# Five feed-forward networks by block products: the operand T4 summed by VectorE into another buffer, and a new order of some steps

## The chip, the cores and the metric

One core of one Trainium2 chip runs the kernel. The metric is the device time of one execution in microseconds (us); smaller is better.

## The reference

A block of attention, pooling, memory attention and a feed-forward network is followed by a second block of four more feed-forward networks, a gated convolution and a differential attention. There are 256 tokens of 1024 features, all in float32. What the change touches are the five feed-forward networks (FFN 0 to 4). Cut to what matters:

```
hn = rmsnorm(h, g_ffn)
gu = hn @ w_gate_up                                # (256, 1024) @ (1024, 5632)
act = silu(gu[..., :2816]) * gu[..., 2816:]
h = h + act @ w_down                               # (256, 2816) @ (2816, 1024)
# FFN 1 to 4 (second block):
h = h + 0.5 * rmsnorm(swiglu(rmsnorm(h, g[0]), w_gu, w_down), g[1])
```

## The kernel before

**Numbers.** Each float32 operand of a large product is split into a high part (a rounded copy, made by ScalarE, ACT in the profile) and a low part (operand minus high part, made by VectorE, DVE). TensorE (PE) then runs three matmuls per tile: low x by high w, high x by low w, high x by high w (lines 1959 to 1961 for the wide products, 2414 to 2416 for the down products). A piece of weights of 128 partitions x 2048 numbers is a *unit*. Units have running numbers; ACT writes the high part of a unit to `whi` (line 686 from a loaded buffer, line 975 from a block), DVE the low part to `wlo` (line 1235). Both have three places in rotation, and ACT may write unit u only when PE has used unit u-3 (`hi_free`). PE starts a unit when the semaphore `w_lo` says that its low part is written.

**Blocks.** Of the gate and up weights of an FFN, column groups of 512 + 256 are treated in three steps (`PAIRS`, p = 0, 1, 2). In a step, four blocks B11, B12, B21, B22 of the weights are multiplied by seven products P1 to P7 instead of eight, from sums of blocks (T1 = B11 + B12, T2 = T1 + B22, T3 = B12 + B22, T4 = T2 + B21) and sums of x (`xsum`; the high part is line 1011, the low part line 1688). T1 and T2 are made by DVE (`weight_sum`, line 1251). T3 and T4 are made by a DMA from GpSimd (POOL) that adds the weights in HBM to what stands in SBUF (`add_block`, lines 548 and 554): T3 in the place of B12 (`Z[:, 1, :]`), T4 in the place of T2 (`VD`). So T4 can only start when P6, which uses T2, has its low part written. B11 stands in `Z[:, 0, :]`, B21 in `QT`, B22 in `nat`, T1 in `KT`.

**Order.** All order is written out by hand, once for each engine's program, and engines meet only at semaphores. PE's order in the first step (p = 0) of an FFN is: turn the activations of the first group (line 2439), P1, down product Da, turn, P5, down product Dn, P6, P3, P7, P2, P4, wide product Na, turns, Nb. In the later steps it is P1, Da, turn, P5, P6, Db, P3, P7, Dn, P2, P4, Na, Nb. DVE's order in the first step before the change:

```
                block("P1", 0)
                weights("Da", 0)
                act_out(0)
                ... (ylo: low part of the x sums) ... act_of(1) ... block("P5")
                (T2, in FFN 0, 2 and 4)   weights("Dn")   act_out(1)
                block("P6") block("P3") block("P7") block("P2") result(0) result(1) block("P4")
```

`act_out(d)` is the high part (ACT, line 1002) and the low part (DVE, line 1676) of turned activations, and down product d waits for it. `act_of` makes activations of a group (DVE, line 1645). `result` combines products (DVE, lines 1656, 1658, 1660). `row_stat` on POOL makes the scale of a row's norm (lines 591, 592).

**Loads.** SyncE (SP) issues all plain loads in one order (a unit's load is line 378, a block's load line 392), each behind a wait on `w_lo`. A block for the next step is loaded when the products of this step that read its place have their low part: B11 after P1, B22 after P3, B12 after P7, B21 after P2. The first blocks of FFN 2 are loaded after the four units N0a, N0b, N1a, N1b.

**Before FFN 2** DVE splits the units of the convolution's last product and N0a and N0b (`split_at(*range(U_COUT + 2, U_COUT + 6))`), then updates h (lines 1322, 1327), and PE turns h (line 1953).

Of the kernel before, what the change touches and what calls it, by code (L numbers as in the profile page):

```python
# [24 lines left out]
ALU = mybir.AluOpType  # L25
# [8 lines left out]
HALF = 512  # L34
# [100 lines left out]
def build(nc, a, out):  # L135
# [5 lines left out]
    with ctx:  # L141
# [29 lines left out]
        def act_parts(d):  # L171
# [59 lines left out]
              "T3": WB["B12"]}  # L231
        WT["T4"] = WT["T2"]
# [52 lines left out]
        t3_in, t4_in = sem("block_B22_added_to_B12"), sem("block_B21_added_to_T2")  # L285
# [85 lines left out]
        def _(sp):  # L371
# [22 lines left out]
            def ffn(f, w_gu, w_dn, first_blocks=None, next_gu=None):  # L394
# [28 lines left out]
                up("N0b", 0)  # L423
                up("N1a", 0)
# [5 lines left out]
                if f in (0, 2):  # L430
# [3 lines left out]
                first_block("B12")  # L434
                first_block("B22")
# [5 lines left out]
                for p in range(PAIRS):  # L441
                    if p:
                        up("Na", p)
                        up("Nb", p)
                    next_block("B11", "P1", p)
                    next_block("B22", "P3", p)
                    next_block("B12", "P7", p)
                    down("Da", p + 1)
                    next_block("B21", "P2", p)
                    down("Db", p + 1)  # L450
                    down("Dn", p + 1)
# [49 lines left out]
        def _(pool):  # L501
# [38 lines left out]
            def add_block(f, p, w_gu, before_t4=None):  # L540
# [5 lines left out]
                pool.wait_ge(t_ok, 2 * n + 1)  # L546
                for i in (0, 2):
                    pool.dma_start(r[:, i:i + 2, :], gu[:, 4 + i:6 + i, col:col + HALF], accum_op=ALU.add).then_inc(t3_in, 16)
                if before_t4:
                    before_t4()  # L550
                r = WT["T4"].rearrange("p (k c) -> p k c", k=4)
                pool.wait_ge(w_lo, U_FFN[f] + OP["P6", p] - 1)
                for i in (0, 2):
                    pool.dma_start(r[:, i:i + 2, :], gu[:, 4 + i:6 + i, col - FF:col - FF + HALF], accum_op=ALU.add)\
                        .then_inc(t4_in, 16)
# [67 lines left out]
            add_block(1, 0, a["ffn_w_gu_2"][0, 0], lambda: row_stat("h3"))  # L623
# [5 lines left out]
            for n, g in enumerate((2, 4)):  # L629

                pool.wait_ge(ev_a, EV_CIN + g + 1)
                pool.wait_ge(ev_d, EV_CIN + g + 1)
                pool.tensor_tensor(conv_places[g - 1], conv_places[g - 1], conv_places[g], ALU.mult).then_inc(conv_p, 1)
            row_stat("y1")
            post_gain(2, 0, 5)
            row_stat("h5")
            for p in range(PAIRS):
                add_block(2, p, a["ffn_w_gu_2"][0, 1])
            def stats_before_ffn3():
                row_stat("y2")  # L640
                post_gain(3, 1, 1)
                row_stat("h6")

            add_block(3, 0, a["ffn_w_gu_2"][1, 0], stats_before_ffn3)
# [25 lines left out]
        def _(act):  # L670
# [288 lines left out]
            def ffn(f, stat, reader, gain, k0=0, kv=False):  # L959
# [8 lines left out]
                def block(name, p):  # L968

                    u, n = u0 + OP[name, p], PAIRS * f + p  # L970
                    src = OPERAND[name]
                    ready = {"T1": (t_ok, 2 * n + 1), "T2": (t_ok, 2 * n + 2), "T3": (t3_in, 32 * (n + 1)), "T4": (t4_in, 32 * (n + 1))}
# [36 lines left out]
                weights("Da", 0)  # L1009
                act.wait_ge(sx_ok, f + 1)  # L1010
                act.activation(yhi[:, :, :], xsum, ACT.Copy).then_inc(sx_hi, 1)
                act_out(0)
# [210 lines left out]
        def _(dve):  # L1223
# [18 lines left out]
            def weight_sum(i, n):  # L1242

                out, a_name, b_in_name = {1: ("T1", "B11", "B12"), 2: ("T2", "T1", "B22")}[i]
                dve.wait_ge(b_in[b_in_name], 32 * (n + 1))
                if i == 1:
                    dve.wait_ge(b_in["B11"], 32 * (n + 1))
                else:
                    dve.wait_ge(t_ok, 2 * n + 1)
                src = WT[a_name] if i == 2 else WB[a_name]  # L1250
# [371 lines left out]
            def ffn(f, stat, reader, gain, update=lambda t: None, late_split=None, kv=False):  # L1622
                u0 = U_FFN[f]
                if f:
                    turned(reader, lambda k: gain + k, u0, update, late_split,
                           (lambda: None) if f % 2 else lambda: weight_sum(1, PAIRS * f))
# [175 lines left out]
            split_at(*range(U_COUT + 2, U_COUT + 6))  # L1802
# [972 lines left out]
```

## Time and profile before

| | us |
|---|---|
| median of 3 runs | 1286.18 |
| lowest and highest | 1285.98, 1287.18 |
| the profiled execution, its own time | 1285.98 |
| span of the profile (first to last instruction) | 1284.2 |
| PE busy | 1265.7 |
| DVE busy | 971.6 |
| ACT busy | 761.7 |
| POOL busy | 187.0 |

The span is the time from the first to the last instruction on the core. The profiled execution is one of the runs, and its own time is 1.8 us more than its span. Busy time of PE is the union of its matmuls as modelled. Back to back, wide matmuls start 0.227 us apart, while each is shown with some 0.39 us, so the idle time shown before a matmul is about 0.15 us less than what its start is late.

### The profile page before, as it was taken

The page shows a single profiled execution, that of the slowest core. Times are in us where ns is not written, and L with a number is a line of the kernel's source. Part 1 is how long each engine was busy: PE and PEld are TensorE (multiplying, and loading weights), DVE is VectorE, ACT ScalarE, POOL GpSimd, SP SyncE. Part 2 cuts the span into 40 slices and gives each one's busy share as a digit, 9 for nine tenths or more (in the row PEclk, how much of TensorE's full clock was granted, in tenths as well). Part 3 has the DMA queues.
Part 4 walks back from the last instruction along what each step waited for, and adds up shares of the span by engine and source line. Part 5 has one row for each costly group of instructions (what it writes and reads, how often), then busy time and mean ns, then how long its engine had stood idle before and what let it go on. Part 6 is the DMA issues. An engine that isn't in the chain of part 4 may idle for free.

```text
span 1284.2 us, 15428 instructions
## 1 busy us (share of the span) xinstructions
PE 1265.7 (99%) x5957; PEld 1040.3 (81%) x5957; DVE 971.6 (76%) x997; ACT 761.7 (59%) x963; POOL 187.0 (15%) x206
## 2 busy tenths in 40 slices
PE   9999999999999999999999999999999999999998
PEld 7888887888888888788778888878888877778886
DVE  6766688787788777766888778887877568987874
ACT  6675575556466555645665555665656567665562
POOL 6141130100120010100401001210101001301000
PEclk9999999999999999999999999999999999999999
DMA  9534498878749774554988888488755535878842
GB/s 332 169 99 164 134 288 260 224 231 279 212 133 284 251 184 165 183 197 164 315 225 223 270 257 263 148 243 264 175 170 179 184 113 161 276 239 221 265 121 76
DMA packets 149112, 267.86 MB, mean 209 GB/s; under 512 B 8704, under 2 KB 60088, under 8 KB 149040
## 3 DMA queue, kind: packets, MB, share of 16 engines
q1 hardware_dynamic: 130432, 229.67, 51.4%
q0 software_dynamic: 18160, 36.10, 15.8%
q8 instruction: 47, 0.77, 0.2%
q10 hardware_dynamic: 448, 1.12, 0.2%
q14 instruction: 25, 0.20, 0.0%
HBM read 265.81 MB, written 1.05 MB: 208 GB/s over the span
## 4 chain that ended last, share of the span: by engine, by line
PE 81%; DVE 9%; DMA 4%; ACT 3%; POOL 2%; issue 1%; DVEq 0%; ACTq 0%
PE B L1959 15%; PE B L1961 15%; PE B L1960 15%; PE B L2416 6%; PE B L2414 6%; PE B L2415 6%; DVE w_lo L1235 4%; PE T L1959 3%; PE T L1961 3%; PE T L1960 3%; DMA VD<-in_ffn_w_gu 3%; PE T L2439 2%; ACT w_hi L975 1%; DMA VD<-in_w_gate_up 1%; POOL row_var L591 1%
## 5 line engine op out<-in xcount | busy, mean ns | idle before, releaser
L1235 DVE TENSOR_TENSOR w_lo<-w_raw,w_hi 128x2048 fp32r<-128x2048 f32 x149 | 342.0, 2296 | 145.3 <-ACT w_hi L686 145.2
L686 ACT ACTIVATE w_hi<-w_raw 128x2048 fp32r<-128x2048 f32 x149 | 285.0, 1916 | 136.4 <-PE B L2416 96.2
L1959 PE MATMUL B<-w_hi,xt_lo 128*128 128x512 f32 x732 | 292.0, 399 | 4.7 <-DVE xt_lo L1260 2.2
L1961 PE MATMUL B<-w_hi,xt_hi 128*128 128x512 f32 x732 | 285.9, 391 | 0.0
L1960 PE MATMUL B<-w_lo,xt_hi 128*128 128x512 f32 x732 | 285.5, 390 | 0.0
L2414 PE MATMUL B<-w_hi,act_lo 128*128 128x512 f32 x440 | 172.3, 392 | 1.1 <-DVE act_lo L1676 1.1
L2416 PE MATMUL B<-w_hi,act_hi 128*128 128x512 f32 x440 | 171.4, 390 | 0.0
L2415 PE MATMUL B<-w_lo,act_hi 128*128 128x512 f32 x440 | 171.3, 389 | 0.0
L1959 PEld LDWEIGHTS B<-w_hi,xt_lo 128*128 128x128 f32 x732 | 137.5, 188 | 38.5 <-issue 6.2
L1961 PEld LDWEIGHTS B<-w_hi,xt_hi 128*128 128x128 f32 x732 | 137.4, 188 | 29.3
L1960 PEld LDWEIGHTS B<-w_lo,xt_hi 128*128 128x128 f32 x732 | 137.6, 188 | 26.1
L2414 PEld LDWEIGHTS B<-w_hi,act_lo 128*128 128x128 f32 x440 | 82.6, 188 | 19.1 <-DVE w_lo L1235 2.3
L2416 PEld LDWEIGHTS B<-w_hi,act_hi 128*128 128x128 f32 x440 | 82.6, 188 | 17.3
L2415 PEld LDWEIGHTS B<-w_lo,act_hi 128*128 128x128 f32 x440 | 82.6, 188 | 16.9
L1959 PE MATMUL B<-w_hi,mem_T_lo 128*128 128x512 f32 x216 | 87.8, 406 | 0.0
L1961 PE MATMUL B<-w_hi,mem_T_hi 128*128 128x512 f32 x216 | 84.5, 391 | 0.0
L1960 PE MATMUL B<-w_lo,mem_T_hi 128*128 128x512 f32 x216 | 84.2, 390 | 0.0
L1235 DVE TENSOR_TENSOR w_lo<-Z,w_hi 128x2048 fp32r<-128x2048 f32 x30 | 68.6, 2287 | 19.8 <-ACT w_hi L975 19.8
L591 POOL TENSOR_SCALAR row_var<-row_squares 128x1 f32<-128x1 f32 x32 | 32.8, 1024 | 345.9 <-ACT junk L708 345.0
L1002 ACT ACTIVATE act_hi<-T 128x512 fp32r<-128x512 f32 x55 | 31.1, 593 | 84.7 <-PE T L2439 84.7
L1235 DVE TENSOR_TENSOR w_lo<-VD,w_hi 128x2048 fp32r<-128x2048 f32 x30 | 68.5, 2285 | 4.1 <-ACT w_hi L975 4.0
L975 ACT ACTIVATE w_hi<-Z 128x2048 fp32r<-128x2048 f32 x30 | 57.4, 1913 | 20.6 <-PE B L2416 17.4
(313 smaller groups left out, 2004.2 us busy)
## 6 DMA issues: line engine op xcount, KB each, us to landing
w_raw<-in_ffn_w_down SPq DMA_DIRECT2D x88, 512.0 KB, 4.8
w_raw<-in_ffn_w_gu SPq DMA_DIRECT2D x80, 512.0 KB, 5.2
Z<-in_ffn_w_gu SPq DMA_DIRECT2D x48, 512.0 KB, 7.5
nat<-in_ffn_w_gu SPq DMA_DIRECT2D x24, 512.0 KB, 8.7
QT<-in_ffn_w_gu SPq DMA_DIRECT2D x24, 512.0 KB, 7.5
Z<-in_ffn_w_gu POOLq DMA_DIRECT2D x24, 512.0 KB, 7.7
VD<-in_ffn_w_gu POOLq DMA_DIRECT2D x24, 512.0 KB, 7.6
w_raw<-in_conv_w_in SPq DMA_DIRECT2D x24, 512.0 KB, 4.7
```

Of the source, the lines that this page charges most:

```text
L591: link(pool.tensor_scalar(v, SS[:, s, t, 0:1], SS[:, s, t, 1:2], MEAN[name] * EPS, ALU.add, ALU.add))
L686: act.activation(whi[home(u)][:, :], raw[slot][:, :], ACT.Copy).then_inc(w_hi, 1)
L975: act.activation(whi[home(u)][:, :], (WB[src] if src in WB else WT[src]), ACT.Copy).then_inc(w_hi, 1)
L1002: act.activation(act_parts(d)[0][:, :], (XB if d and d % 3 == 0 else T[0])[:, :], ACT.Copy)\
L1235: dve.tensor_tensor(wlo[home(u)][:, :], src, whi[home(u)][:, :].bitcast(F32), ALU.subtract).then_inc(w_lo, 1)
L1959: pe.matmul(bank[:, :], lo[:, k, x], whi[s][:, c], start=first, stop=False, skip_group_check=more)
L1960: pe.matmul(bank[:, :], hi[:, k, x], wlo[s][:, c], start=False, stop=False, skip_group_check=more)
L1961: return pe.matmul(bank[:, :], hi[:, k, x], whi[s][:, c], start=False, stop=last, skip_group_check=more)
L2414: pe.matmul(o, lo[:, x], whi[slot][:, c], start=d == 0 and k == 0, stop=False)
L2415: pe.matmul(o, hi[:, x], wlo[slot][:, c], start=False, stop=False)
L2416: ins = pe.matmul(o, hi[:, x], whi[slot][:, c], start=False, stop=d == FJ - 1 and k == 1)
L2439: ins = pe.transpose(bank[:, (2 * k + t) * P:(2 * k + t) * P + P], actn[:, t, c0 + k * P:c0 + k * P + P], ident[:, :])
```

## The change

1. T4 is no longer added by a DMA of POOL into the place of T2, but by DVE (`weight_sum(4)`, T2 + B21) into the place of B11. DVE does it in the first step after the low part of P7 (`sums(4, p)`, ahead of `result(0)` and P2), in the later steps after the low part of P6.
2. B11 of the next step is loaded by SP after the low part of P4 (behind B21), where it was loaded after that of P1.
3. In the first step ACT makes the high part of the x sums ahead of the high part of Da; DVE makes `act_out(0)` ahead of Da and `act_out(1)` ahead of Dn; P2 and `result(0)` change places.
4. For FFN 2, SP loads B11, B12 and B22 right after N0b; DVE makes T1 between the low parts of N0a and N0b, and T2 where T1 was (between the updates of h and the low parts of x), so T2 is no longer made inside the first step. POOL issues the T3 addition of that step ahead of `row_stat("y1")`.
5. On POOL, `row_stat` and `post_gain` calls that stood between the T3 and T4 additions now stand behind the T3 addition.

```
-        WT["T4"] = WT["T2"]
+              "T3": WB["B12"], "T4": WB["B11"]}
...
+                if f == 2:
+                    for w in first_blocks:
+                        sp.wait_ge(*w)
+                    first_block("B11")
+                    first_block("B12")
+                    first_block("B22")
                 up("N1a", 0)
...
-                    next_block("B11", "P1", p)
                     next_block("B22", "P3", p)
                     next_block("B12", "P7", p)
                     down("Da", p + 1)
                     next_block("B21", "P2", p)
+                    next_block("B11", "P4", p)
...
-                r = WT["T4"].rearrange("p (k c) -> p k c", k=4)
-                pool.wait_ge(w_lo, U_FFN[f] + OP["P6", p] - 1)
-                for i in (0, 2):
-                    pool.dma_start(r[:, i:i + 2, :], gu[:, 4 + i:6 + i, col - FF:col - FF + HALF], accum_op=ALU.add)\
-                        .then_inc(t4_in, 16)
...
+            add_block(2, 0, a["ffn_w_gu_2"][0, 1])
             row_stat("y1")
...
 (ACT)          block("P1", 0)
-                weights("Da", 0)
                 act.wait_ge(sx_ok, f + 1)
                 act.activation(yhi[:, :, :], xsum, ACT.Copy).then_inc(sx_hi, 1)
+                weights("Da", 0)
                 act_out(0)
...
 (DVE)          block("P1", 0)
+                act_out(0)
                 weights("Da", 0)
-                act_out(0)
...
                         block("P6", p)
+                        sums(4, p)
                         weights("Db", p)
                         act_out(3 * p + 1)
                     else:
-                        if f % 2 == 0:
+                        if f in (0, 4):
                             sums(2, p)
+                        act_out(1)
                         weights("Dn", p)
-                        act_out(1)
                         block("P6", p)
                     block("P3", p)
                     block("P7", p)
                     if p:
                         weights("Dn", p)
-                        result(0, p)
-                        block("P2", p)
                     else:
-                        block("P2", p)
-                        result(0, p)
+                        sums(4, p)
+                    result(0, p)
+                    block("P2", p)
                     result(1, p)
                     block("P4", p)
...
-            split_at(*range(U_COUT + 2, U_COUT + 6))
+            split_at(*range(U_COUT + 2, U_COUT + 5))
+            weight_sum(1, 2 * PAIRS)
+            split_at(U_COUT + 5)
```

## Rows read from the trace of the kernel before

**Rows 1.** The page: busy time of PE, and its granted clock in 40 slices.

```profile
PE 1265.7 (99%) x5957; PEld 1040.3 (81%) x5957; DVE 971.6 (76%) x997; ACT 761.7 (59%) x963; POOL 187.0 (15%) x206
PEclk9999999999999999999999999999999999999999
```

**Rows 2.** Waits of PE: line waited for, us in total, times, longest us.

```profile
PE T L1959 <- DVE w_lo L1235: 4.5, 5, 1.8
PE B L2414 <- DVE act_lo L1676: 1.1, 3, 0.5
```

**Rows 3.** The chain that ended last, first step of FFN 1 (start, duration, what).

```profile
383.47 9.37 DMA VD<-in_ffn_w_gu
392.86 1.93 ACT w_hi L975
```

**Rows 4.** Timelines of DVE, ACT and PE, first step of FFN 1 up to Da.

```profile
365.54 0.69 DVE L1620 TENSOR_TENSOR work<-work 128x512 f32<-128x512 f32 x1
366.46 1.91 ACT L1011 ACTIVATE mem_T_hi<-work 128x2048 fp32r<-128x2048 f32 x1
368.40 0.60 PE L2439 MATMUL T<-ident,work 128*128 128x128 f32 x4
369.04 0.60 ACT L1002 ACTIVATE act_hi<-T 128x512 fp32r<-128x512 f32 x1 [0.67 <-PE T L2439]
370.55 0.68 DVE L1676 TENSOR_TENSOR act_lo<-T,act_hi 128x512 fp32r<-128x512 f32 x1
371.58 0.39 PE L2414 MATMUL B<-w_hi,act_lo 128*128 128x512 f32 x1
```

**Rows 5.** The same timelines in FFN 4: last sum of x, turn.

```profile
1117.85 0.69 DVE L1620 TENSOR_TENSOR work<-work 128x512 f32<-128x512 f32 x1
1121.58 0.60 PE L2439 MATMUL T<-ident,work 128*128 128x128 f32 x4
```

**Rows 6.** Timelines of DVE and PE, first step of FFN 1: low part of Dn, turn, Dn.

```profile
376.34 2.28 DVE L1235 TENSOR_TENSOR w_lo<-w_raw,w_hi 128x2048 fp32r<-128x2048 f32 x1
377.03 0.60 PE L2439 MATMUL T<-ident,work 128*128 128x128 f32 x4
380.24 0.39 PE L2414 MATMUL B<-w_hi,act_lo 128*128 128x512 f32 x1
```

**Rows 7.** Timelines of DVE and PE, first step of FFN 1: P7, P2, P4.

```profile
387.88 2.29 DVE L1235 TENSOR_TENSOR w_lo<-Z,w_hi 128x2048 fp32r<-128x2048 f32 x1 [2.72 <-ACT w_hi L975]
391.03 2.29 DVE L1235 TENSOR_TENSOR w_lo<-QT,w_hi 128x2048 fp32r<-128x2048 f32 x1 [0.85 <-ACT w_hi L975]
393.83 0.39 PE L1959 MATMUL B<-w_hi,xt_lo 128*128 128x512 f32 x1
394.81 2.29 DVE L1235 TENSOR_TENSOR w_lo<-VD,w_hi 128x2048 fp32r<-128x2048 f32 x1
397.25 0.47 PE L1959 MATMUL T<-w_hi,xt_lo 128*128 128x512 f32 x1 [0.53 <-DVE w_lo L1235]
```

**Rows 8.** Timeline of DVE, FFN 1: T1 for the second step, Db's low part there.

```profile
403.35 2.29 DVE L1251 TENSOR_TENSOR KT<-Z 128x2048 f32<-128x2048 f32 x1
422.26 2.29 DVE L1235 TENSOR_TENSOR w_lo<-w_raw,w_hi 128x2048 fp32r<-128x2048 f32 x1 [2.52 <-ACT w_hi L686]
```

**Rows 9.** The instructions on tile Z: its transfers, from issue to landing.

```profile
DMA to landing us min/median/max: 4.3/7.6/12.3
```

**Rows 10.** Timelines of SP, DVE and PE ahead of FFN 2.

```profile
605.18 3.12 SPq L378 DMA_DIRECT2D w_raw<-in_ffn_w_gu  x4
612.57 2.29 DVE L1235 TENSOR_TENSOR mem_T_lo<-w_raw,mem_T_hi 128x2048 fp32r<-128x2048 f32 x1 [0.44 <-ACT mem_T_hi L686]
616.09 1.42 DVE L1327 SCALAR_TENSOR_TENSOR h<-tmp,row_rstd,h 128x512 f32<-128x512 f32 x2
618.27 0.60 PE L1953 MATMUL B<-ident,h 128*128 128x128 f32 x4
```

**Rows 11.** Busy time by stretch: PE, PEld, DVE, ACT, POOL, granted clock, DMA share, GB/s.

```profile
609.00:610.00 1.00, 1.00 (x6) 0.84 (x5) 0.17 (x1) 0.80 (x1) 0.00 (x0) 1.00 1.08 376
```

More of the change, by code:

```diff
@@ L230, in build @@
         WT = {"T1": KT[:, :, :].rearrange("p c t -> p (c t)"), "T2": VD[:, :, :].rearrange("p t c -> p (t c)"),
-              "T3": WB["B12"]}
-        WT["T4"] = WT["T2"]
+              "T3": WB["B12"], "T4": WB["B11"]}
         OPERAND = {"P1": "B11", "P2": "B21", "P3": "B22", "P4": "T4", "P5": "T1", "P6": "T2", "P7": "T3"}
@@ L284, in build @@
         t_ok = sem("weight_sums_ready")
-        t3_in, t4_in = sem("block_B22_added_to_B12"), sem("block_B21_added_to_T2")
+        t3_in = sem("block_B22_added_to_B12")
         sx_ok, sx_hi, sx_lo = sem("x_sums_ready"), sem("x_sums_hi_written"), sem("x_sums_lo_written")
@@ L429, in ffn @@
                 up("N1b", 0)
-                if f in (0, 2):
+                if f == 0:
                     for w in first_blocks:
@@ L433, in ffn @@
                     first_block("B11")
-                first_block("B12")
-                first_block("B22")
+                if f != 2:
+                    first_block("B12")
+                    first_block("B22")
                 down("Da", 0)
@@ L539, in _, with add_block @@
             pool.dma_start(wpool[:, :, :], a["w_pool"][0].rearrange("g c d -> c g d")).then_inc(in_wpool, 16)
-            def add_block(f, p, w_gu, before_t4=None):
+            def add_block(f, p, w_gu):
                 n = PAIRS * f + p
@@ L545, in add_block @@
                 r = WT["T3"].rearrange("p (k c) -> p k c", k=4)
-                pool.wait_ge(t_ok, 2 * n + 1)
+                pool.wait_ge(t_ok, 3 * n + 1)
                 for i in (0, 2):
                     pool.dma_start(r[:, i:i + 2, :], gu[:, 4 + i:6 + i, col:col + HALF], accum_op=ALU.add).then_inc(t3_in, 16)
-                if before_t4:
-                    before_t4()
-                r = WT["T4"].rearrange("p (k c) -> p k c", k=4)
-                pool.wait_ge(w_lo, U_FFN[f] + OP["P6", p] - 1)
-                for i in (0, 2):
-                    pool.dma_start(r[:, i:i + 2, :], gu[:, 4 + i:6 + i, col - FF:col - FF + HALF], accum_op=ALU.add)\
-                        .then_inc(t4_in, 16)
             def post_gain(b, layer, i):
@@ L622, in _ @@
                 add_block(0, p, a["w_gate_up"][0])
-            add_block(1, 0, a["ffn_w_gu_2"][0, 0], lambda: row_stat("h3"))
+            add_block(1, 0, a["ffn_w_gu_2"][0, 0])
+            row_stat("h3")
             for p in range(1, PAIRS):
@@ L636, in _ @@
             row_stat("h5")
-            for p in range(PAIRS):
+            for p in range(1, PAIRS):
                 add_block(2, p, a["ffn_w_gu_2"][0, 1])
[L639 to L644, printed above, removed]
+            add_block(3, 0, a["ffn_w_gu_2"][1, 0])
+            row_stat("y2")
+            post_gain(3, 1, 1)
+            row_stat("h6")
             for p in range(1, PAIRS):
@@ L971, in block @@
                     src = OPERAND[name]
-                    ready = {"T1": (t_ok, 2 * n + 1), "T2": (t_ok, 2 * n + 2), "T3": (t3_in, 32 * (n + 1)), "T4": (t4_in, 32 * (n + 1))}
+                    ready = {"T1": (t_ok, 3 * n + 1), "T2": (t_ok, 3 * n + 2), "T3": (t3_in, 32 * (n + 1)), "T4": (t_ok, 3 * n + 3)}
                     act.wait_ge(*((b_in[src], 32 * (n + 1)) if src in WB else ready[src]))
@@ L1242, in weight_sum @@
             def weight_sum(i, n):
-                out, a_name, b_in_name = {1: ("T1", "B11", "B12"), 2: ("T2", "T1", "B22")}[i]
+                out, a_name, b_in_name = {1: ("T1", "B11", "B12"), 2: ("T2", "T1", "B22"), 4: ("T4", "T2", "B21")}[i]
                 dve.wait_ge(b_in[b_in_name], 32 * (n + 1))
@@ L1248, in weight_sum @@
                 else:
-                    dve.wait_ge(t_ok, 2 * n + 1)
-                src = WT[a_name] if i == 2 else WB[a_name]
+                    dve.wait_ge(t_ok, 3 * n + i // 2)
+                src = WT[a_name] if i in (2, 4) else WB[a_name]
                 dve.tensor_tensor(WT[out], src, WB[b_in_name], ALU.add).then_inc(t_ok, 1)
@@ L1625, in ffn @@
                     turned(reader, lambda k: gain + k, u0, update, late_split,
-                           (lambda: None) if f % 2 else lambda: weight_sum(1, PAIRS * f))
+                           (lambda: None) if f % 2 else lambda: weight_sum(2 if f == 2 else 1, PAIRS * f))
                 def weights(name, p):
```

## The prediction

> **What bounds the kernel now.** I read the page first, for PE's share and its clock: PE is busy 1265.7 of 1284.2 us at the full granted clock, 2.4 GHz [rows 1]. So what the change can win is PE's waits, and what delays PE by more than a unit's slack costs in full, since nothing later lets PE catch up. The waits of PE then say whom it waits for. P4's first matmul waits 4.5 us in all for a low part, in the five first steps, and Dn's 1.1 us for the low part of activations in FFN 0, 2 and 4 [rows 2]. The front's note on modelled ends adds 0.15 us to each: 5.3 us and 1.6 us. The chain of FFN 1 shows why P4 is late: the adding DMA takes 9.37 us, and only then comes ACT's high part [rows 3]. In the ten later steps P4 has no wait. All else is timelines of the first step, engine by engine, to see what is late next.
>
> **Edit 1, T4 on DVE.** It removes 15 adding pairs of DMAs and adds 15 sums on DVE. The same form (T1, 128 x 2048) shows 2.29 us, and I count 2.20 from start to start, as for the low parts [rows 7, 8] (391.03 to 393.24). DVE has room on average, so the place decides.
>
> In the later steps the sum stands ahead of Db's low part, before which DVE idles 2.52 us until ACT is done [rows 8]. 2.20 fits; cost nothing. Without that cover it would be 2.20 us x 10 at most.
>
> In the first step it stands between P7's low part and P2's, along with result(0) (0.61 us), which trades places with P2. Call L the start of P7's low part (387.88 in FFN 1). L is set by PE: ACT's high part of P7 waits for PE to finish Dn. Before, P2's low part started at L + 3.15 after 0.85 us of idle time, and PE began P2 at L + 5.95 [rows 7]. Now: P7's low part 2.21, T4 2.20, result(0) 0.61, so P2's low part runs from L + 5.02 to L + 7.31, and PE, 0.15 later, starts at L + 7.46 instead of L + 5.95. That is 1.5 us of new waiting. P4's high part on ACT is ready in time; DVE goes on with result(1) (0.62) and P4's low part from L + 7.85 to L + 10.14, so PE starts P4 at L + 10.29. P2 itself ends at L + 7.46 + 2.72 (12 matmuls x 0.227) = L + 10.18. Without any wait P4 would start at L + 8.67. So the first step now loses 1.62 us there, five times 8.1 us, against 5.3 us removed: **+2.8 us**. The DMA's wait goes, and P2's low part is late in its stead.
>
> **Edit 2, B11 loaded late.** T1 of the next step starts 6.3 us after the end of P4's low part (397.10 to 403.35) [rows 7, 8]. The load is issued then, its second half 0.5 us later, and lands after 4.3 to 12.3 us, median 7.6 [rows 9]. The median holds queueing behind other blocks; the bytes themselves flow at about 376 GB/s or more [rows 11], 2.8 us for a block, and the adding DMA that occupied the engines in this place is gone. I take 4.3 to 5.8 us, a landing 4.8 to 6.3 us after P4: no wait. DVE's sum has about 1.0 us behind it before PE sees Da's low part late. At the median the cost would be 0.5 + 7.6 - 6.3 - 1.0 = 0.8 us per first step (4 us), at the longest 5.5 us (27 us). It cannot be a gain.
>
> **Edit 3, order in the first step.** DVE now does act_out(0), then Da's low part, and both stand behind ACT. ACT must wait for the last sum of x, then does the x sums' high part (1.82 from start to start), Da's high part (1.82), and the activations' (0.60). In FFN 1 the last sum ends 366.23, so the activations' high part ends at 366.27 + 3.64 + 0.60 = 370.5; then act_lo 0.61, Da's low part 2.29 and 0.15 to PE: 373.55, against 371.58 before [rows 4]. **+2.0 us.** Even with an instant ACT it would be 1.1: turn (368.40), 1.24 until the high part is done, 0.61 + 2.29 + 0.15 gives 372.7. Which of the two binds follows from the lead of the last sum over the turn: 2.86 us in FFN 1 (365.54 to 368.40) and 2.88 in FFN 3, but 3.53, 3.76 and 3.73 in FFN 0, 2 and 4 [rows 4, 5]. So 1.4, 2.0, 1.1, 2.0 and 1.1 us: **+7.6**.
>
> The same for Dn: its low part was made while PE did Da (376.34), before the turn at 377.03, and hid the wait for the activations [rows 6]. Now: turn, 1.24, 0.61, 2.29, 0.15, that is 4.3 us from the turn to Dn's first matmul, against 3.2 us on PE (380.24 - 377.03): +1.1 us in FFN 1 and 3. In FFN 0 and 4, DVE is late through T2; counted on from Da's late low part (x sums' low part 2.2, act_of 0.8, P5 2.2, T2 2.2, act_lo 0.6, Dn 2.3, +0.15) Dn comes 1.6 to 1.7 us late, where it was 0.68 and 0.46 before: +0.9 and +1.2. FFN 2 has T2 out of the way and keeps the 1.1 in place of 0.46: +0.65. Together **+5.0**. Where DVE was idle or early before, it now waits with Da's and Dn's low parts queued behind it. That is the work that hid the wait.
>
> **Edit 4, T1 ahead of N0b before FFN 2.** SP issues N0b at 605.18 [rows 10], then three blocks in place of N1a. N0b, B11 and B12 are 3.15 MB; about 1.5 us after the first issue they begin to flow, and at 376 GB/s [rows 11] they end at 606.7 + 8.4 = 615.1. DVE had N0b's low part at 612.57 [rows 10] with no block to wait for. Now it sits at T1's wait: T1 615.2 to 617.4, N0b to 619.7, the two products for h 1.3 more to 621.0. POOL, which must give the scale of that row, has issued the T3 addition first, behind T1, and is ready by about the same time (617.4 + 2.5 + 1.0 = 620.9). h, which started at 616.09, starts at 621.0, 4.9 us late, and PE's second pair of turns, at 618.27 right behind h [rows 10], moves by as much: **+4.8 us**. Bounds: blocks that landed at once would leave only the 2.2 of T1 (+2.0); 12.3 from an issue at 608 [rows 9] gives 620.3, +10. T2 in T1's old place costs the same as T1 did there; its removal from the step is counted above. N1a and N1b are needed only after 627.
>
> **Edit 5, POOL's order** costs nothing apart from that: T3 is wanted only at P7, and the rows' statistics no longer stand behind T4's wait.
>
> **The sum** is made against the profiled execution, 1285.98, which lies 0.2 below the median 1286.18: 2.8 + 0 + 7.6 + 5.0 + 4.8 = +20.2; I round to +20 and put it on the median: **1306.2 us**.
>
> **Rivals.**
> - *Faster: the wait for T4 is all that matters.* The orders would cost nothing if PE were later than DVE in the first steps by more than 2 us, so that all new waits fell into slack. Then 1286.2 - 5.3 - 1.6 = 1279.3. For it: the chain that ended last runs through the DMA in every first step [rows 3]. Against it: P2's low part was 0.6 us early only (393.24 for 393.83), Da's 1 us [rows 4, 7]. It decides from 1.5 us of slack at P2 on. 6%.
> - *B11 late*, at the median landing or later: +4 us up to +27, 1310 to 1333. For it: the median row [rows 9]. Against: the queue is shorter now. 10%.
> - *Milder*: T1 ahead of FFN 2 finds its blocks early, or ACT and DVE slip by less than I string together; half of edits 3 and 4 gone: 1286.2 + 2.8 + 6.3 + 2.4, about 1298. 14%.
> - *The clock falls in the gap before FFN 2.* The longest idle time of PE in the first steps is 1.8 us and leaves the clock at full [rows 1, 2]; a gap of nearly 5 us stands in no row. If one to two units (2.72 us each at 2.4 GHz) ran at 1.2 GHz behind it, 2.7 to 5.4 us more, about 1310. The Trainium skill ("TensorE: Matmul & The Clock Gate", section "What's actually happening") says that an idle PE falls to 1.2 GHz and must be busy for a while to return; by that rule the gap would bring this about. 10%.
> - *The change doesn't do what it says*, for instance since the compiler orders nothing: excluded, the orders are each engine's own program.
>
> **How the numbers follow.** The forecast has 60%, 1302 to 1310. A measurement of this kernel can tell about 0.2% from no change (2.6 us). Slower by over 0.2%: 0.60 + 0.10 + 0.14 + 0.10 - 0.01 = 0.93; I give 0.92. Same: 0.02, faster: 0.06. The range leaves out the faster case and most of the tail of the B11 case, and keeps the milder one and the clock: 1296 to 1313.
>
> **What would show it.** In the profile after: P4's wait on a low part from a DMA is gone, and in each first step P2's first matmul has about 1.35 us of idle time shown; Da's first matmul waits 1 to 2 us and Dn's 1 to 1.5 us in all five; ahead of FFN 2 DVE waits for block B12 and PE stands 4 to 5 us before a turn; before Db in the later steps DVE idles 0.3 instead of 2.5 us. Idle PE time rises by about 20 us. I am wrong if Da and Dn start without waits, if T1 waits for B11 in the second steps, or if the granted clock drops.

## The result, and the profile of the changed kernel

| | median us | lowest, highest | profiled execution | its span |
|---|---|---|---|---|
| before | 1286.62 | 1285.98, 1287.18 | 1285.98 | 1284.2 |
| changed | 1308.05 | 1307.2, 1308.52 | 1308.08 | 1306.3 |

The change makes the kernel slower: 1.0166 of the time before (95% interval 1.0148 to 1.0183), 21.4 us between the medians of four runs each, 22.1 us between the spans. The forecast was 1306.2 us, and 1308.05 lies in its range.

The page of the changed kernel, busy time and granted clock, against [rows 1]:

```profile
PE 1270.9 (97%) x5957; PEld 1041.5 (80%) x5957; DVE 1003.9 (77%) x1012; ACT 762.6 (58%) x963; POOL 149.9 (11%) x176
PEclk9999999999999999999899999999999999999999
```

DVE has its 15 sums more (1012 instructions for 997, 32 us), POOL 30 instructions fewer. PE does the same 5957 matmuls; it is busy 5.2 us longer and idle 16.9 us longer (1306.3 - 1270.9 = 35.4 against 18.5). One digit of the clock's row has fallen to 8.

Waits of PE in the changed kernel (line waited for, us in total, times, longest), against [rows 2]:

```profile
PE B L2415 <- DVE w_lo L1234: 12.0, 10, 1.7
PE B L1960 <- DVE w_lo L1234: 6.7, 6, 1.2
PE T L1954 <- DVE h L1326: 5.1, 1, 5.1
```

The row of P4 is gone, as is that of the activations' low part. In their place stand Da and Dn, five each (line 2415), P2 (five of the six in the second row), and one wait of 5.1 us for h. The first step of FFN 1 shows each of them; this is the changed kernel's timelines of DVE, ACT and PE, against [rows 4, 6, 7]:

```profile
367.23 0.69 DVE L1619 TENSOR_TENSOR work<-work 128x512 f32<-128x512 f32 x1
367.95 1.92 ACT L1009 ACTIVATE mem_T_hi<-work 128x2048 fp32r<-128x2048 f32 x1 [1.49 <-DVE work L1619]
369.78 1.90 ACT L685 ACTIVATE w_hi<-w_raw 128x2048 fp32r<-128x2048 f32 x1
370.10 0.60 PE L2440 MATMUL T<-ident,work 128*128 128x128 f32 x4
371.58 0.58 ACT L1001 ACTIVATE act_hi<-T 128x512 fp32r<-128x512 f32 x1
372.19 0.69 DVE L1675 TENSOR_TENSOR act_lo<-T,act_hi 128x512 fp32r<-128x512 f32 x1 [2.07 <-ACT act_hi L1001]
372.79 2.28 DVE L1234 TENSOR_TENSOR w_lo<-w_raw,w_hi 128x2048 fp32r<-128x2048 f32 x1
375.13 0.50 PE L2415 MATMUL B<-w_hi,act_lo 128*128 128x512 f32 x1 [1.70 <-DVE w_lo L1234]
375.47 0.39 PE L2416 MATMUL B<-w_lo,act_hi 128*128 128x512 f32 x1
...
380.71 0.60 PE L2440 MATMUL T<-ident,work 128*128 128x128 f32 x4
381.98 0.69 DVE L1675 TENSOR_TENSOR act_lo<-T,act_hi 128x512 fp32r<-128x512 f32 x1 [1.71 <-ACT act_hi L1001]
382.59 2.28 DVE L1234 TENSOR_TENSOR w_lo<-w_raw,w_hi 128x2048 fp32r<-128x2048 f32 x1
384.92 0.50 PE L2415 MATMUL B<-w_hi,act_lo 128*128 128x512 f32 x1 [0.84 <-DVE w_lo L1234]
...
392.70 2.29 DVE L1234 TENSOR_TENSOR w_lo<-Z,w_hi 128x2048 fp32r<-128x2048 f32 x1 [3.42 <-ACT w_hi L974]
394.91 2.29 DVE L1250 TENSOR_TENSOR Z<-VD,QT 128x2048 f32<-128x2048 f32 x1
397.11 0.69 DVE L1655 TENSOR_TENSOR work<-B,work 128x512 f32<-128x512 f32 x1
397.71 2.28 DVE L1234 TENSOR_TENSOR w_lo<-QT,w_hi 128x2048 fp32r<-128x2048 f32 x1
400.05 0.50 PE L1960 MATMUL B<-w_hi,xt_lo 128*128 128x512 f32 x1 [1.24 <-DVE w_lo L1234]
400.50 2.29 DVE L1234 TENSOR_TENSOR w_lo<-Z,w_hi 128x2048 fp32r<-128x2048 f32 x1
402.94 0.47 PE L1960 MATMUL T<-w_hi,xt_lo 128*128 128x512 f32 x1
```

Read it in three pieces. *Da:* ACT does three things in a row from 367.95 to 372.16, DVE waits 2.07 us for the last of them with Da's low part queued behind, and PE starts 5.03 us after the turn, where it took 3.18 [rows 4]. *Dn:* 4.21 us from turn to Dn, the chain of the forecast (4.3), where it took 3.21 [rows 6]. *P7 to P4:* DVE idles 3.42 us before P7's low part, and only then makes T4 and `result(0)`, with P2's low part behind both. P4 then starts 2.89 us after P2, of which 2.83 are P2's own time: T4 itself is never waited for, and P4's low part, which ends at 402.79, is just in time.

What was to be hidden was hidden. The next step of FFN 1 in the changed kernel, ACT's high part of B11, T1, then T4 and Db's low part, against [rows 8]:

```profile
408.75 1.93 ACT L974 ACTIVATE w_hi<-Z 128x2048 fp32r<-128x2048 f32 x1 [1.75 <-DMA Z<-in_ffn_w_gu]
409.03 2.29 DVE L1250 TENSOR_TENSOR KT<-Z 128x2048 f32<-128x2048 f32 x1
...
425.34 2.29 DVE L1250 TENSOR_TENSOR Z<-VD,QT 128x2048 f32<-128x2048 f32 x1
427.95 2.29 DVE L1234 TENSOR_TENSOR w_lo<-w_raw,w_hi 128x2048 fp32r<-128x2048 f32 x1 [0.32 <-ACT w_hi L685]
```

The sum has eaten DVE's idle time before Db (2.52 to 0.32 us) and costs nothing. B11, now loaded late, holds ACT until 408.75, but T1 starts at 409.03 without a wait: a margin of 0.3 us.

Ahead of FFN 2, the changed kernel's timelines of SP, DVE, POOL and PE, against [rows 10]:

```profile
611.94 2.14 SPq L391 DMA_DIRECT2D Z<-in_ffn_w_gu  x4
621.77 2.29 DVE L1250 TENSOR_TENSOR KT<-Z 128x2048 f32<-128x2048 f32 x1 [3.92 <-DMA Z<-in_ffn_w_gu]
624.36 2.49 POOL L554 DMA_DIRECT2D Z<-in_ffn_w_gu  x2 [31.84 <-DVE KT L1250]
627.99 1.41 DVE L1326 SCALAR_TENSOR_TENSOR h<-tmp,row_rstd,h 128x512 f32<-128x512 f32 x2 [0.53 <-POOL row_rstd L591]
628.80 1.12 PE L1954 MATMUL T<-ident,h 128*128 128x128 f32 x4 [5.08 <-DVE h L1326]
...
631.85 0.63 PE L1960 MATMUL B<-w_hi,xt_lo 128*128 128x512 f32 x1
632.27 0.63 PE L1961 MATMUL B<-w_lo,xt_hi 128*128 128x512 f32 x1
```

and its busy time by stretch there (columns as in [rows 11]; the granted clock stands third from the end):

```profile
626.00:627.00 1.00, 0.00 (x0) 0.00 (x0) 1.00 (x3) 0.00 (x0) 0.91 (x2) 0.99 1.11 350
627.00:628.00 1.00, 0.00 (x0) 0.00 (x0) 0.47 (x2) 0.00 (x0) 0.80 (x2) 0.50 1.10 349
632.00:633.00 1.00, 1.00 (x4) 0.81 (x3) 0.96 (x3) 0.91 (x4) 0.00 (x0) 0.50 1.07 283
634.00:635.00 1.00, 1.00 (x6) 0.83 (x5) 0.80 (x2) 0.72 (x2) 0.10 (x1) 1.00 1.06 297
```

DVE stands 3.92 us at T1 for the blocks. POOL, which must give the scale of the row, issues the T3 addition behind T1 first, and the last wait before h is for POOL. PE stands 5.08 us, and in the gap its granted clock goes from 0.99 to 0.50, 1.2 GHz; the wide matmuls behind it start 0.42 us apart instead of 0.227. At 634 the clock is back at 1.00.

How much later PE is than before, along the time: +1.7 us at the start of FFN 1, +5.7 at the last product ahead of FFN 2, +12.2 at FFN 2's first turn (643.33 to 655.53), +15.65 at FFN 3, +19.5 at FFN 4, +22.1 at the end. So FFN 0 to 4 cost 1.7, 4.0, 3.45, 3.8 and 2.6 us, and the stretch ahead of FFN 2 costs 6.5.

### The profile page after: what moved, and what is told of

Read it like the earlier page. It is cut to its first block, busy times and chain, and to the rows that moved or that the text cites. A ratio compares the mean times of both kernels' runs of the same rounds, so it can differ in the third digit from the quotient of the medians.

```text
span 1306.3 us, 15428 instructions
## 1 busy us (share of the span) xinstructions
PE 1270.9 (97%) x5957; PEld 1041.5 (80%) x5957; DVE 1003.9 (77%) x1012; ACT 762.6 (58%) x963; POOL 149.9 (11%) x176
## 4 chain that ended last, share of the span: by engine, by line
PE 82%; DVE 9%; ACT 3%; issue 3%; POOL 3%; DMA 1%; SPq 0%; DVEq 0%; ACTq 0%
PE B L1960 14%; PE B L1962 14%; PE B L1961 14%; PE B L2415 7%; PE B L2417 7%; PE B L2416 7%; DVE w_lo L1234 4%; PE T L1960 4%; PE T L1962 3%; PE T L1961 3%; PE T L2440 2%; POOL row_var L590 1%; ACT w_hi L685 1%; POOL row_rstd L591 1%; DMA Z<-in_ffn_w_gu 1%
## 5 line engine op out<-in xcount | busy, mean ns | idle before, releaser
L1960 PE MATMUL B<-w_hi,xt_lo 128*128 128x512 f32 x732 | 293.4, 401 | 10.3 <-DVE w_lo L1234 6.7
L1234 DVE TENSOR_TENSOR w_lo<-Z,w_hi 128x2048 fp32r<-128x2048 f32 x45 | 103.0, 2289 | 21.5 <-ACT w_hi L974 21.5
L974 ACT ACTIVATE w_hi<-Z 128x2048 fp32r<-128x2048 f32 x45 | 86.3, 1918 | 48.5 <-PE B L2417 21.7
L554 POOL DMA_DIRECT2D Z<-in_ffn_w_gu x24 | 29.3, 1445 | 492.3 <-DVE KT L1250 492.3
```

Source lines behind the costliest of these rows:

```text
L1234: dve.tensor_tensor(wlo[home(u)][:, :], src, whi[home(u)][:, :].bitcast(F32), ALU.subtract).then_inc(w_lo, 1)
L1960: pe.matmul(bank[:, :], lo[:, k, x], whi[s][:, c], start=first, stop=False, skip_group_check=more)
```

## The experiments

Each kernel was timed beside the kernel before (medians 1285.99, 1286.41, 1286.14 and 1285.75 in the four groups), and its ratio is to those runs.

### The three parts alone

Only the orders of edit 3, in the kernel before (P2 and `result(0)` stay as they are):

```
 (ACT)          block("P1", 0)
-                weights("Da", 0)
                 ... x sums' high part ...
+                weights("Da", 0)
 (DVE)          block("P1", 0)
-                weights("Da", 0)
                 act_out(0)
+                weights("Da", 0)
...
-                        weights("Dn", p)
                         act_out(1)
+                        weights("Dn", p)
```

> The kernel before with edit 3 alone (high part of the x sums ahead of Da's on ScalarE, act_out(0) ahead of Da and act_out(1) ahead of Dn on VectorE), T4 still by DMA. Theory 'Da and Dn late': Da's first matmul waits 1.1 us (FFN 0, 2, 4) and 1.85 us (FFN 1, 3) from start to start, Dn's 1.0 to 1.4 us where it was 1.6 us in all: 7.0 + 6.3 - 1.6 = +11.7 us, about 1298. Rival 'the order is free, the delays of the changed kernel come from T4 and the loads': 1286 to 1287. The wait for T4 stays 5.3 us in both, since DMA and PE shift together.

Measured: 1307.28 us, 1.0171 (1.0157 to 1.0185). All the loss of the full change from this part alone, almost twice what was expected. Waits of PE:

```profile
PE B L2414 <- DVE w_lo L1235: 11.4, 10, 1.7
PE T L1959 <- DVE w_lo L1235: 10.3, 5, 2.4
```

The first row is as expected: Da's and Dn's starts are 6.9 and 6.1 us late in all. The second is P4's, 4.5 us before [rows 2] and now 10.3. T4's DMA doesn't start later against PE (both are some 4.7 us later than before in FFN 1), it takes longer. From the chain of this kernel in FFN 1:

```profile
388.12 11.14 DMA VD<-in_ffn_w_gu
```

11.14 us for 9.37 [rows 3]. (Both rows are of the second half of the block, 512 KB, from its issue to its landing.) Over the five FFNs it takes 11.11, 11.14, 10.64, 11.07 and 11.49 us, before 10.96, 9.37, 9.58, 9.54 and 10.04: 6.0 us more, and P4 starts 5.8 us later in all. What else flows is seen at the two queues. POOL's issue of the addition and SP's of the load of B22, in the kernel before:

```profile
382.69 2.49 POOL L554 DMA_DIRECT2D VD<-in_ffn_w_gu  x2 [20.60 <-DVE w_lo L1235]
385.19 0.98 SPq L392 DMA_DIRECT2D nat<-in_ffn_w_gu  x2
```

and in the kernel with the new orders:

```profile
387.33 2.49 POOL L554 DMA_DIRECT2D VD<-in_ffn_w_gu  x2 [23.58 <-DVE w_lo L1235]
389.27 1.22 SPq L392 DMA_DIRECT2D nat<-in_ffn_w_gu  x2
```

B22's load is released by P3's low part. Now that DVE is late, P3's low part stands right behind P6's, and the load follows the addition by 1.94 us instead of 2.50. All ten additions fall into two groups: with the load 1.93 or 1.94 us behind they take 10.64 to 11.49 us (FFN 0 before among them), with it 2.13 to 2.50 us behind, 9.37 to 10.04. The later steps of FFN 1 to 4 of the same two traces fit this: there B22's load follows 7.3 us or more behind, or not at all, and the second half lands 7.7 to 8.4 us after its issue in 15 of 16 additions (9.8 us in the one left). That the load is what slows the addition was read from these transfers, and not tried by itself.

Then the clock, busy time by stretch:

```profile
402.00:403.00 1.00, 0.00 (x0) 0.00 (x0) 1.00 (x1) 1.00 (x2) 0.00 (x0) 1.00 1.01 401
405.00:406.00 1.00, 1.00 (x4) 0.81 (x3) 1.00 (x2) 0.00 (x0) 0.00 (x0) 0.50 1.05 387
```

Behind P4's wait of 2.16 us nine matmuls of FFN 1 took 3.7 us instead of 2.0 at 1.2 GHz, and the clock fell likewise in FFN 4 behind 2.42 us. 6.9 + 6.1 - 1.6 (the old waits of Dn) + 5.8 at P4 + 3.4 for the clock = 20.6, against 20.9 between the spans. Two small things that this sum leaves out nearly cancel: the second matmul behind each wait starts late (0.9 us in all, see the last section), and PE was 0.6 us earlier than before already ahead of the first Da. The expectation had taken P4's wait, and the clock, as given.

T4 on DVE, edits 1, 2 and 5 with P2 and `result(0)` in their new order, all other orders old:

```
-        WT["T4"] = WT["T2"]
+              "T3": WB["B12"], "T4": WB["B11"]}
...
                         block("P6", p)
+                        sums(4, p)
                         weights("Db", p)
...
+                        sums(4, p)
+                    result(0, p)
+                    block("P2", p)
```

> The kernel before with edits 1 and 2 alone: T4 by VectorE into the place of B11 after P7's low part, B11 loaded after P4, result(0) ahead of P2. Theory 'P2 is late in place of P4': five waits of 1.39 us at P2 for 5.3 us removed at P4, +1.6 us, about 1288. Rival 'the DMA's wait was the price and VectorE's room hides the sum': -5.3 us, about 1281. Rival 'B11 comes late': 4 us or more slower.

Measured: 1288.58 us, 1.0019 (1.0011 to 1.0028), +2.6. The waits of P4 are gone but for 0.04 us or less each, and P2's five are in their place, 1.39 us each from start to start.

The rival that all this would make it faster is refuted here: the DMA is gone, and the kernel is slightly slower.

T1 ahead of N0b before FFN 2, edit 4 with POOL's part of it, in the kernel before:

```
                 up("N0b", 0)
+                if f == 2: ... first_block("B11"), ("B12"), ("B22")
...
-            split_at(*range(U_COUT + 2, U_COUT + 6))
+            split_at(*range(U_COUT + 2, U_COUT + 5))
+            weight_sum(1, 2 * PAIRS)
+            split_at(U_COUT + 5)
```

> The kernel before with edit 4 alone (FFN 2's blocks loaded after N0b, T1 between the low parts of N0a and N0b, T2 in T1's old place, T3's addition ahead of the row's scale on GpSimd). Theory 'T1 waits for its blocks and holds h up': PE idles about 5 us ahead of the turns, the granted clock falls to half for some us behind it (another 2 us), one wait of 0.8 us and Dn's 0.46 us go: +5.5 to +6.5 us, about 1292.5. Rival 'earlier loads are harmless or help': 1286 or less.

Measured: 1291.32 us, 1.0044 (1.0031 to 1.0058), +5.3, a little below the +5.5 to +6.5 expected. PE idles 5.34 us before the turn of h, and the clock stands at 0.50 from 623 to 625.

The parts alone give 21.3, 2.6 and 5.3 us, 29.2 in all; together they give 21.4. T4 on DVE takes away the very DMA that the new order lengthens, and with it 5.8 us of waits and the two falls of the clock behind them.

### One part of the change undone

> The changed kernel with edit 3 undone (old order around Da and Dn). Theory 'in the changed kernel the order costs only the waits at Da and Dn' (7.7 us, and 5.9 us less the 1.5 us that stood there before): about 12 us faster than the changed kernel, 1296. Rival 'the order costs what it cost alone' (21 us, as on top of the kernel before): 1287.

The changed kernel with ACT's and DVE's orders at Da and Dn as before: 1294.39 us, 1.0061 (1.0048 to 1.0075), 13.7 us less than the changed kernel. So the order costs 13.7 us within the change and 21.3 without T4 on DVE.

```
-                        act_out(1)
                         weights("Dn", p)
+                        act_out(1)
```

(and the same at Da, on both engines).

> The changed kernel with T1 back in its old place before FFN 2 (T2 back in the first step, T3's addition back behind the rows' scales), the blocks still loaded after N0b. Theory 'VectorE's T1 behind its loads is what holds h up, the early loads are harmless': the gap of 5.2 us and the clock's fall are gone, 6.5 to 7 us faster than the changed kernel, about 1301.3. Rival 'three blocks in front of N1a delay the units': 1304 or more, with a wait of PE for N1a or N1b.

The changed kernel with T1, T2 and POOL's calls ahead of FFN 2 back in their old places, while the early loads stay:

```
-            split_at(*range(U_COUT + 2, U_COUT + 5))
-            weight_sum(1, 2 * PAIRS)
-            split_at(U_COUT + 5)
+            split_at(*range(U_COUT + 2, U_COUT + 6))
```

1300.85 us, 1.0111 (1.0097 to 1.0125), 7.2 less than the changed kernel; the gap is gone and the clock is at full for the whole span. It is the place of T1, with T2 and POOL's calls, that costs, not the loads.

> The changed kernel with 20 more small matmuls of the identity (0.2 us each) on PE where it idles 5 us ahead of the turns of FFN 2. They compute nothing that is used. Theory 'behind the gap PE runs some 6 us at 1.2 GHz and loses about 2 us to it': granted clock 0.999 again, 2 us faster than the changed kernel, about 1306. Rival 'the fall of the clock is covered by waits that PE has there anyway': 1308.

This one puts twenty more 128 x 128 matmuls into PE's program ahead of the turns of h, into a bank that nothing reads, so that PE is busy in the gap:

```
                         if t and k == KD - 1:
+                            for _ in range(20):
+                                pe.matmul(B[5][:, 0:P], ident[:, :], ident[:, :], start=True, stop=True)
```

1306.41 us, 1.0154 (1.014 to 1.0168), 1.64 less than the changed kernel. Busy time by stretch in the same place:

```profile
632.00:633.00 1.00, 1.00 (x6) 0.82 (x5) 0.96 (x3) 0.91 (x4) 0.00 (x0) 1.00 1.07 301
```

The clock holds at 1.00, through the gap too. Da's lateness in FFN 2 falls from 1.83 to 1.03 us; in turn a wait of 0.8 us for x's low part, which PE at half clock did not have, is there again.

### T4 in another place

If T4 on DVE costs because it stands in front of P2's low part, it should gain where DVE idles: between the low parts of P3 and P7, all orders old.

```
                     block("P3", p)
+                    if p == 0:
+                        sums(4, p)
                     block("P7", p)
```

> As t4_only, but in the first step VectorE makes T4 between the low parts of P3 and P7, where it idled 2.7 to 3.5 us, and P2 and result(0) keep their old order. Theory 'the place of the sum decides': no wait at P2; P4 keeps the 0.65 us per first step that result(0) and result(1) ahead of its low part cost, 3.3 us in place of 5.3: -2.0 us, about 1284.6. Rival 'VectorE has no room in the first step anyway': as t4_only, 1288. Rival 'only the DMA matters': 1281.

Measured: 1284.11 us, 0.9986 (0.9977 to 0.9994). Timeline of DVE in FFN 1, T4, P7, P2:

```profile
383.89 2.28 DVE L1242 TENSOR_TENSOR Z<-VD,QT 128x2048 f32<-128x2048 f32 x1
386.69 2.29 DVE L1226 TENSOR_TENSOR w_lo<-Z,w_hi 128x2048 fp32r<-128x2048 f32 x1 [0.52 <-ACT w_hi L966]
389.84 2.29 DVE L1226 TENSOR_TENSOR w_lo<-QT,w_hi 128x2048 fp32r<-128x2048 f32 x1 [0.85 <-ACT w_hi L966]
```

The 2.72 us in which DVE waited for P7's high part [rows 7] have become 0.52, and P2 still has its 0.85. P2 has no wait, P4 one of 0.51 us from start to start in each FFN. Both kernels have the same 15 sums and no adding DMA for T4; with the five sums of the first steps in one place the kernel is 2.6 us slower than before, and with them one place earlier 1.9 us faster (by the interval 0.8 to 3.0). P2 and `result(0)` trade places between the two as well, and that was not tried alone. The rows of DVE speak against it as the cause: in the kernel with only T4 on DVE, P7's low part, T4, `result(0)`, P2's low part, `result(1)` and P4's low part follow each other without idle time (387.70 to 397.79), and PE starts P4 0.15 us behind (397.94). With P2's low part first the same string would end at the same time, and the wait would stand at P4 instead.

On this kernel, P4's low part ahead of `result(0)` and `result(1)`:

```
                         block("P2", p)
+                        block("P4", p)
                         result(0, p)
-                    result(1, p)
-                    block("P4", p)
+                        result(1, p)
```

> As t4_after_p3 (1284.1 us), and in the first step the low part of P4 ahead of result(0) and result(1). Theory 'what is left of P4's wait, 0.51 us in each first step, is VectorE's order': P4 then waits only for result(1), 0.3 us; 1 us faster than t4_after_p3, about 1283. Rival 'results ahead or behind is the same, P4 needs both': 1284.1.

Measured: 1283.91 us, 0.9979 (0.997 to 0.9988). P4's wait falls to 0.31 us each, but in FFN 0 and 3 Da of the second step now starts 0.48 and 0.46 us late: there DVE waits 1.52 and 1.51 us with T1 for B11's landing, against 0.22 us or less in the other three (DVE, FFN 0):

```profile
223.54 2.29 DVE L1242 TENSOR_TENSOR KT<-Z 128x2048 f32<-128x2048 f32 x1 [1.52 <-DMA Z<-in_w_gate_up]
```

The spans differ by 1.1 us from the kernel above, the medians by 0.2: the two are not told apart, and the 1 us expected does not show.

### The orders one by one, where P4's wait does not mix in

Three kernels put one order each on top of the kernel with T4 after P3: `act_out(1)` ahead of Dn; `act_out(0)` ahead of Da on DVE alone; and this with ACT's order (x sums ahead of Da's high part) as well.

> t4_after_p3 (1284.1 us) with act_out(1) ahead of Dn's low part in the first step, nothing else. Theory 'Dn's low part was made while PE did Da, and now starts only behind the turn': Dn's first matmul waits 1.0 to 1.05 us in every FFN, where it was 1.6 us in all: +3.6 us, about 1287.7. Rival 'the activations come first on the path anyway': 1284.

```
-                        weights("Dn", p)
                         act_out(1)
+                        weights("Dn", p)
```

Measured: 1288.11 us, 1.0016 (1.0007 to 1.0025), 4.0 above the kernel it stands on. Dn starts 1.00 to 1.03 us late in all five FFNs.

> t4_after_p3 with act_out(0) ahead of Da's low part on VectorE alone, ScalarE's order old. Theory: Da waits 1.1 us in every FFN (5.5 us; ScalarE's part in the changed kernel is the difference to 1.85 us in FFN 1 and 3), and in FFN 0, 2 and 4 VectorE is 1.1 us later at Dn, 0.7 to 0.95 us each (2.6 us): +8.1 us, about 1292. Rival 'Da has slack of its own': under 1288.

```
 (DVE)          block("P1", 0)
-                weights("Da", 0)
                 act_out(0)
+                weights("Da", 0)
```

Measured: 1292.54 us, 1.0053 (1.004 to 1.0065), +8.4. Da starts 1.00 to 1.03 us late in all five, and Dn 1.46 to 1.52 in FFN 0, 2 and 4, where the old order of Dn passes DVE's lateness on. Waits of PE there:

```profile
PE B L2408 <- DVE w_lo L1226: 4.3, 5, 0.9
PE B L2408 <- DVE act_lo L1667: 4.0, 3, 1.4
```

> t4_after_p3 with both parts of edit 3 at Da (ScalarE: high part of the x sums ahead of Da's; VectorE: act_out(0) ahead of Da's). Theory 'ScalarE adds only in FFN 1 and 3, where the last sum of x comes late': Da waits 1.0 to 1.2 us in FFN 0, 2, 4 and 1.85 us in FFN 1 and 3, 6.9 us, Dn 2.7 us: +9.6 us, about 1293.7. Rival 'the two orders add up everywhere': Da 1.85 us in all five, 1296.

```
 (ACT)          block("P1", 0)
-                weights("Da", 0)
                 act.wait_ge(sx_ok, f + 1)
                 act.activation(yhi[:, :, :], xsum, ACT.Copy).then_inc(sx_hi, 1)
+                weights("Da", 0)
```

Measured: 1294.05 us, 1.0062 (1.005 to 1.0075), +9.9. Da is 1.03 us late in FFN 0, 2 and 4 and 1.85 and 1.84 in FFN 1 and 3. The order on ACT thus adds some 0.8 us where the last sum of x comes late, and nothing elsewhere; DVE's order costs 1.0 us everywhere.

### An attempt at a better kernel

On the kernel with P4's low part first: Dn's low part and `act_out(1)` ahead of T2, and T4 right behind T2, both in the old order otherwise.

```
-                        if f % 2 == 0:
-                            sums(2, p)
                         weights("Dn", p)
                         act_out(1)
+                        if f % 2 == 0:
+                            sums(2, p)
+                        sums(4, p)
                         block("P6", p)
                     block("P3", p)
-                    if p == 0:
-                        sums(4, p)
                     block("P7", p)
```

> As p3_p4first (1283.9 us), and in the first step Dn's low part and act_out(1) ahead of T2 and T4, so that P6 waits a little closer to its time and Dn not at all. Theory 'every wait in the first steps is a place in VectorE's order': Dn's wait in FFN 0, 2 and 4 (0.68, 0.46 and 0.46 us from start to start) goes too: 1.6 us faster than p3_p4first, about 1282.3. Rival 'P6 becomes late, since T2 now stands behind the activations': a wait at P6 of up to 0.5 us in FFN 0, 2 and 4, and 1283.5 to 1284.

Measured: 1284.5 us, 0.9991 (0.9982 to 1.0), no gain over the kernel that it stands on. The waits of Dn (1.1 us in all as shown) are gone, but the rival is there too: P6 now starts 0.28 us late in FFN 0, 2 and 4, and its second matmul is slow as well. P4's start is earlier than there by 0.6 and 0.5 us in FFN 0 and 2, and Da of the second step gives back 0.2 to 0.4 us in each of FFN 0, 2 and 4, with T1 waiting 1.2 to 1.8 us for B11 (PE in FFN 0):

```profile
233.31 0.50 PE L2409 MATMUL B<-w_hi,act_lo 128*128 128x512 f32 x1 [0.58 <-DVE w_lo L1226]
```

At P4 of FFN 4 PE is 0.07 us earlier, and at the end 0.2 later. The expected 1282.3 was missed. The fastest versions measured are the two with T4 after P3, 0.1 to 0.2% faster than before.

## Why the prediction was right, and where it was not

Sign and size were right (1306.2 for 1308.05, +20 for +21.4), and the mechanism was the one given: work moved ahead of what PE needs next, on an engine that had room on average. One of my own signs of being wrong came in all the same: "if the granted clock drops". It dropped, to 0.50 ahead of FFN 2, and the sum had put the clock at nothing. Term by term, from start to start:

| term | predicted | measured |
|---|---|---|
| P4's waits gone, P2's new | +2.8 | +1.7 |
| Da | +7.6 | +7.7 |
| Dn | +5.0 | +4.3 |
| ahead of FFN 2 | +4.8 | +6.5 |
| T4 in the later steps, late B11, POOL's order | 0 | 0 |
| second matmul behind a wait, new waits less old | | +1.4 |
| left over | | 0.5 |
| together | +20.2 | 22.1 between the spans |

Some of the closeness is luck: the first and third terms were 1.1 and 0.7 us too high, and FFN 2, the second matmuls and what is left over 3.6 us too low.

**P2 and P4.** P2's wait came nearly as worked out (1.39 us each, 1.5 predicted). Of the 0.1 for P4 on top, 0 to 0.04 us each stand at its first matmul, 0.13 in all, and 0.08 at its second, which starts 0.31 us behind the first (402.94, 403.25) instead of 0.227. 1.39 x 5 + 0.13 - 5.3 = +1.7. T4 alone measured +2.6: its own starts give +1.8, the slow second matmul of P2 0.11 us five times, and PE was 0.26 us later than before already ahead of the first P2.

**Da.** 1.17, 1.85, 1.83, 1.82 and 1.03 us, for 1.4, 2.0, 1.1, 2.0 and 1.1. The two binding chains are shown apart by the kernels with one order each: 1.0 by DVE's order alone, 1.85 where ACT's string of three binds. FFN 2 is the miss. Its last sum of x led the turn by 3.76 us before, and here by 2.87 (652.66 to 655.53): behind the gap DVE was late and the string of ACT bound there too. With PE kept busy in the gap Da has 1.03 again, so these 0.8 us belong to the clock.

**Dn.** The chain of 4.3 us from the turn is right to 0.1 us, and 1.0 of it lies bare in FFN 1, 2 and 3. In FFN 0 and 4 Dn came 1.42 and 1.40 us late; I had counted DVE's string through T2 to 1.6 to 1.7. That, and the 1.0 where I had 1.1, is the 0.7 us too much.

**Ahead of FFN 2.** The place, the wait for the blocks and the order on POOL came as told, but the step "PE's second pair of turns moves by as much" as h is wrong. PE had about 1 us of slack there before: h starts at 616.09, and the turns of it only at 617.83, when PE is done with the product before, whose last matmul starts at 617.60. The row of the kernel before:

```profile
617.83 0.60 PE L1953 MATMUL T<-ident,h 128*128 128x128 f32 x4
```

The row of 618.27, which I took for what follows h, is the second of two such groups. In the changed kernel the turns start 0.81 us after h does. And h came 6.2 us later, not 4.9: T1 started about 0.9 later than I had the blocks landing, and POOL some 0.4 after T1. 6.2 - 1.0 = 5.2 us of gap. The two errors nearly cancel, which is luck. Then **the clock fell**, which I gave 10% as a rival: the turns and nine wide matmuls behind the gap took about 2.0 us more, of which 0.8 came back, since the wait for x's low part at 626.86 before had gone. 5.2 + 2.0 - 0.8 = 6.4, against 6.5 by the offsets. The kernel kept busy in the gap measures the net worth of the clock, the 0.8 us at Da included: 1.64 us, a loss below the 2.7 to 5.4 us of the rival, as the clock was back at 634. The Trainium skill ("TensorE: Matmul & The Clock Gate", section "What's actually happening") says that the lower clock is the engine's idle state and that activity lifts it; this trace agrees, 0.99 to 0.50 within a gap of 5.08 us, and 1.00 throughout where the gap was filled. I should have weighed it as the likely case, since the gap stood in my own sum.

**What I held to cost nothing.** T4 in the later steps had its cover of 2.52 us and used 2.2 of it; PE has no new wait in any of the ten. B11 was in time: the queue was shorter, as argued. Its transfers took, from issue to landing in the changed kernel, all of the tile Z taken together, against [rows 9]:

```profile
DMA to landing us min/median/max: 3.7/5.4/14.2
```

The margin for T1 is 0.3 us in FFN 1, so in a kernel whose DVE is earlier, B11 is the next thing late, as P4's low part placed first showed.

**A hidden coupling** that neither sum nor rivals held: as long as T4 is a DMA, a DVE that is late pushes another load up against it. The order alone costs 21.3 us, not the 12.6 of my terms; in the full change this does not show, since the DMA is gone. That the terms could be added up at all is owed to this.

**Idle time.** PE's idle time rises by 16.9 us, not the 20 predicted: matmuls at the lower clock count as busy, and each wait shows some 0.15 us less than its start is late.

**What stays open.** 0.5 us of the 22.1 between the spans lies in no term. That B22's load slows the addition rests on the transfers of two traces and no experiment.

## What to carry to other kernels

An engine with a quarter of its time free takes no work for nothing: what decides is whether, at the place of insertion, it waits for something else anyway. Taking T4 from the DMA to DVE cost 2.6 us with the sum in front of the operand that the matmul engine wanted next, and won 1.9 with it one place earlier, in a wait of 2.7 us. Before an operation is put ahead of another on an in-order engine, ask what it waits for: a conversion that waits for a turn holds up the independent one behind it, which had been made in the shade until then. And price parts of a change together where one starts what another waits for.

## What the runs showed of the hardware

- The granted clock of PE fell to half behind waits much shorter than 5 us: in the kernel with only the orders it reads 0.50 from 404 to 407 behind 2.16 us of idle time (FFN 1) and from 1172 to 1175 behind 2.42 us (FFN 4), but 1.00 behind 2.06 and 2.11 us in FFN 0 and 3 of the same kernel. These are four places, and no run varied the length of a wait alone.
- A DMA that adds into SBUF is slow and easily slowed. While the addition of T4 was almost alone under way (423 to 428 in the kernel before), 196 GB/s moved at a DMA share of 1.08; with plain loads (393 to 405) it was 404 GB/s at 1.04. On the changed kernel's page POOL's halves of T3's addition (512 KB) take a median of 7.9 us from issue to landing, SP's plain halves of blocks and units from the same weights 4.7 to 5.0; on the page before, with T4's additions under way as well, SP's halves of blocks take 7.5 to 8.7. The second half of T4's addition takes 7.7 to 11.49 us, and longer the closer the next load follows.
- A wait costs more than its idle time. At the 15 new waits of the changed kernel the second matmul starts 0.33 to 0.35 us behind the first instead of 0.227 (375.13 to 375.47 above), 0.11 us each; at P4, and at the old waits of P4 and Dn, it is 0.30 or 0.31, 0.08 us each. 15 x 0.11 + 5 x 0.08 - 8 x 0.08 is the 1.4 us in the table. The length of the wait does not decide it: P4 has 0.31 behind 2.42 us of idle time (1170.86 with only the orders), and a wait of 0.18 us has 0.34 (1088.96 before). What does stays open.
- Small operations of POOL last until a large one of DVE is over. The same 128 x 1 operation (line 591 before, 590 in the changed kernel) takes 0.97 us at 614.05 in the kernel before, where DVE is in a low part of 128 x 2048 that ends at 614.86, and 0.30 at 626.94 in the changed one, where DVE multiplies a product from PSUM by the gain (line 1321). Of the 26 behind 160 us in the kernel before, the 15 that start without such a low part or sum take 0.29 to 0.31 us. Six that start inside one take 0.96 to 1.33, and five that start where two follow each other 3.08 to 3.10. Each of these eleven ends 0.1 to 0.2 us behind DVE's operation.
